# Where the last, ragged columns of the softmax denominator are summed in a block-causal attention kernel on eight cores

**Profile.** How to read it: one execution, slowest core, us unless ns; L and a number is a source line. 1 busy time by engine, 2 the same in 40 slices (tenths; PEclk the granted TensorE clock), 3 DMA queues, 4 the chain that set the end, 5 groups by cost and what they waited for, 6 DMA issues and landing times.

```text
span 721.7 us, 12773 instructions; the slowest of 8 cores (696.6 to 721.7 us)
## 1 busy us (share of the span) xinstructions
PE 663.2 (92%) x4313; PEld 371.2 (51%) x4313; DVE 401.4 (56%) x695; ACT 404.0 (56%) x640; POOL 67.8 (9%) x93
## 2 busy tenths in 40 slices
PE   0799868999999999999999899999999999999993
PEld 0345536766666644465564465464464464444441
DVE  0546343533553678657556664866766774334352
ACT  2236331240685888786578887787898862222221
POOL 2504020560010100100020000000000000000000
PEclk9999999999999999999999999999999999999997
DMA  8999999492059001828020001057039652512221
GB/s 182 217 250 221 196 208 176 104 168 45 0 96 183 9 5 30 157 50 207 0 64 23 1 2 33 1 100 151 16 49 191 229 188 77 175 59 95 81 89 63
DMA packets 19554, 75.61 MB, mean 105 GB/s; under 512 B 3208, under 2 KB 5320, under 8 KB 16784
## 3 DMA queue, kind: packets, MB, share of 16 engines
q0 software_dynamic: 9728, 44.86, 33.7%
q1 hardware_dynamic: 9744, 29.75, 12.1%
HBM read 100.05 MB, written 8.91 MB: 151 GB/s over the span
## 4 chain that ended last, share of the span: by engine, by line
PE 75%; DMA 10%; ACT 4%; issue 4%; DVE 3%; POOL 1%; POOLq 1%; SPq 0%; DVEq 0%; ACTq 0%
PE psd L705 75%; DMA w_r<-wmk 7%; DMA xs_r<-xu 3%; ACT pmb_r L670 2%; ACT rim_r L670 1%; POOLq L1925 1%; DVE acc_r L673 1%; POOL xs_r L211 1%; POOL w_r L211 0%; ACT V_r L687 0%; DVE accb_r L673 0%; POOLq L1924 0%; DVE p_r L673 0%; SPq L211 0%; DVE xo_r L673 0%
## 5 line engine op out<-in xcount | busy, mean ns | idle before, releaser
L705 PE MATMUL psd<-x_r,w_r 128*128 128x448 bf16 (+2 forms) x1344 | 215.3, 318 | 5.6 <-DVE kmT_r L673 3.1
L705 PEld LDWEIGHTS psd<-x_r,w_r 128*128 128x128 bf16 x1344 | 130.6, 98 | 84.2 <-issue 12.3
L670 ACT ACTIVATE pmb_r<-psd 128x768 bf16<-128x768 f32 (+3 forms) x156 | 129.0, 880 | 19.5 <-PE psd L705 17.5
L705 PE MATMUL psd<-Qn_r,K_r 128*128 128x256 bf16 (+3 forms) x400 | 81.6, 306 | 1.9 <-ACT pmb_r L670 1.0
L705 PE MATMUL psd<-pmb_r,V_r 128*128 128x256 bf16 (+3 forms) x400 | 70.8, 304 | 3.1 <-ACT pmb_r L670 2.4
L670 ACT ACTIVATE junk_r<-xo_r 128x512 f32<-128x512 f32 x34 | 21.4, 629 | 85.9 <-DVE xo_r L673 83.2
L705 PE MATMUL psd<-wo_r,gA_r 128*128 128x512 bf16 (+1 forms) x288 | 64.3, 379 | 1.2 <-ACT pmb_r L670 1.2
L705 PE MATMUL psd<-x_r,wkv_r 128*128 128x512 bf16 (+2 forms) x192 | 35.6, 346 | 24.2 <-DVE x_r L694 19.9
L673 DVE TENSOR_TENSOR p_r<-pmb_r,pmb_r 128x896 bf16<-128x896 bf16 (+2 forms) x64 | 38.7, 608 | 23.6 <-ACT pmb_r L670 19.6
L673 DVE TENSOR_TENSOR xo_r<-psd,xo_r 128x512 f32<-128x512 f32 x34 | 23.4, 689 | 49.5 <-PE psd L705 49.5
L705 PEld LDWEIGHTS psd<-pmb_r,V_r 128*128 128x128 bf16 x400 | 37.2, 98 | 25.3 <-issue 9.6
(11 more groups left out here) (147 smaller groups left out, 901.0 us busy)
## 6 DMA issues: line engine op xcount, KB each, us to landing
w_r<-wti POOLq DMA_DIRECT2D x28, 512.0 KB, 15.2
wo_r<-wo POOLq DMA_DIRECT2D x4, 2048.0 KB, 17.9
xo_r<-xo SPq DMA_DIRECT2D x8, 1024.0 KB, 12.3
out<-xo_r SPq DMA_DIRECT2D x14, 512.0 KB, 2.7
xs_r<-xu POOLq DMA_DIRECT2D x4, 1024.0 KB, 10.5
w_r<-wmk POOLq DMA_DIRECT2D x8, 512.0 KB, 33.9
x_r<-xu POOLq DMA_DIRECT2D x4, 1024.0 KB, 10.5
xs_r<-xu POOLq DMA_DIRECT2D x4, 768.0 KB, 28.5
```

Source lines behind the costliest of these rows:

```text
L670: self.P.op("act", lambda e: e.activation(out=out, in_=in_, func=func, **kw), reads, writes, 0.19 + n / 1200.0)
L705: ins = e.matmul(out, lhsT=l, rhs=r, start=s0, stop=s1, skip_group_check=True)
```

**Old kernel.**

- median of 3 runs: 724.28 us
- the profiled execution: 723.23 us
- its span, slowest core (core 2, role 1): 721.7 us
- core 6 (role 1): 720.5 us
- cores 0 and 4 (role 0): 704.0, 699.5 us
- cores 3 and 7 (role 2): 706.0, 700.7 us
- cores 1 and 5 (role 3): 696.6, 700.0 us
- core 2, PE (TensorE products) busy: 663.2 us, 92%
- core 2, DVE (VectorE) busy: 401.4 us, 56%
- core 2, ACT (ScalarE) busy: 404.0 us, 56%
- core 2, chain that ended last, share of PE: 75%
- core 2, 240 to 595 us: PE waited for ACT, tile `pmb`: 5.6 us in 9 waits
- the same, PE waited for DVE, tile `accb`: 1.5 us in 3 waits

**Computes.**

```python
def block(args):
    qn, qp, b = args
    q_chunk = (b * QUERY_BLOCK + jnp.arange(QUERY_BLOCK)) // CHUNK
    s = (jnp.einsum('bqhd,bkhd->bhqk', qn, k_nope)
         + jnp.einsum('bqhd,bkd->bhqk', qp, k_pe)).astype(jnp.float32) * scale
    mask = k_chunk[None, :] <= q_chunk[:, None]  # block-causal over chunks
    s = jnp.where(mask[None, None], s, NEG)
    p = jax.nn.softmax(s, axis=-1).astype(v.dtype)
    return jnp.einsum('bhqk,bkhd->bqhd', p, v)
```

**Modification.** For roles 0 and 1 the diagonal pieces are no longer added into `acc` on VectorE. Each is kept with its offset in `self.odd`, and `close` sums it over the partitions with a product of its own into the columns of the PSUM bank that hold the block's sum, after the product of `accb`. Roles 2 and 3 are as before.

```diff
+ON_PE = (0, 1)
...
                     self.cp(a[:, :, 0:w], pb[:, :, o:o + w], [pbp], [ap], 2 * w)
                     used[0] = True
+                elif self.role in ON_PE:
+                    self.odd.setdefault(key, []).append((pb, pbp, o, w, c0))
                 else:
                     piece(pb, pbp, o, w, c0)
...
         h, hp = self.accb.pop((p, bq))
         k = self.ps2()
-        self.mm([(self.pf(k + i, 0, W), self.ones, h[:, i, :], True, True, W) for i in range(2)], [self.onesp, hp],
-                [self.PS[k], self.PS[k + 1]], "sum")
+        odd = self.odd.pop((p, bq), [])
+        lst = []
+        for i in range(2):
+            lst.append((self.pf(k + i, 0, W), self.ones, h[:, i, :], True, not odd, W))
+            for j, (x, _, o, w, c0) in enumerate(odd):
+                lst.append((self.pf(k + i, c0, c0 + w), self.ones, x[:, i, o:o + w], False, j == len(odd) - 1, w))
+        self.mm(lst, [self.onesp, hp] + [x[1] for x in odd], [self.PS[k], self.PS[k + 1]], "sum")
...
-        self.tree, self.acc, self.accb, self.wcols, self.rim = {}, {}, {}, {}, {}
+        self.tree, self.acc, self.accb, self.wcols, self.rim, self.odd = {}, {}, {}, {}, {}, {}
```

**Predicted.** The prediction took TensorE on core 2 (role 1) to bound the kernel. From 724.3 us it added 5.5 us of products and took off 2.3 us of idle time: 727.5 us, range 721 to 732.

**After the run.** About level: a run takes 0.36% less time than it did.

The changed kernel took 721.54 us, the median of 9 runs, beside 724.17 us for the kernel before on the same chip; the ratio is 0.9964, with a 95% interval from 0.9952 to 0.9977. That is 2.6 us faster.

A forecast was written before the change was run, and what follows sets the result against it.

The forecast's parts named there:

- TensorE is the bound of role 1: Attention stage, core 2: TensorE is busy 56.4 of 60, 56.5 of 60 and 67.5 of 70 us, so added products lengthen the path.
- the price of the products, 5.5 us: TensorE, role 1: 48 added products of 128, 256 and 384 columns cost about 5.5 us, all on the path.
- VectorE's additions ran beside a busy TensorE: VectorE, role 1: nearly all of the 14.4 us of removed diagonal additions and four small copies overlapped TensorE's work.
- of the 9.7 us of idle time I credit 2.3 us: Late attention windows, TensorE: a shorter chain to the block's sum and evictions taken by VectorE give back 2.3 us.
- The rival: Attention stage: VectorE takes many K and V evictions, most of 9.7 us idle goes, products hide, 720 us; chance of faster 0.15.
- role 0 has room: Role 0 gets some 7 us more of products but has 17 us of slack, so it will not set the end.

**Why the prediction was wrong.**

The forecast was 727.5 us, slower by 3.2 us, and the kernel became 2.6 us faster (724.17 to 721.54 us, ratio 0.9964, 0.9952 to 0.9977). The time lies inside the stated range of 721 to 732 us, and on the other side of no change.

**The main cause.** In the attention stage, additions of diagonal pieces stood at the head of VectorE's chain to the block's summed tile, which the sum product waits for. Without them, VectorE starts the last addition of that chain 2.9 us after the block's last exponential where it was 8.5 us (first block, core 2), and the kernel's scheduler, which makes the whole order anew, puts the first sum product 13.7 us behind the stage's first product with V where it stood at 20.2 us. In that order TensorE waits 4.0 us in the stage where it waited 10.1 us, and the stage is 4.2 us shorter although it holds the added products. The change without its products took 717.59 us beside 723.09 us (ratio 0.9924, 0.9900 to 0.9948): 5.5 us is what the removal gives. The products take 2.9 us of it back, and 2.6 us is left.

**Right: TensorE is the bound of role 1, and products put on it are paid.** With the products added to the kernel before and nothing else changed, it took 728.27 us beside 723.09 us (ratio 1.0070, 1.0052 to 1.0089).

**Mis-sized: the price of the products, 5.5 us.** It was made from the busy time of whole groups, and its own terms add up to 5.2 to 6.6 us. The starts of the added products in the trace give 0.33, 0.16 and 0.05 us a head and block, 4.3 us for the 48. Timed, they cost 5.1 us in the old order (3.8 to 6.4) and 2.9 us in the new one (0.9 to 4.9). The two intervals overlap, so it is not shown that they cost less in the new order; the medians put 2.6 us of the forecast's miss here.

**Right as far as it went: VectorE's additions ran beside a busy TensorE.** With 20 of the 24 additions of role 1 cut to 4 columns a head and the order kept, VectorE had 7.3 us less of them, the stage shortened by 0.5 us and the kernel took 721.98 us beside 723.09 us.

**The step that failed: "of the 9.7 us of idle time I credit 2.3 us".** This was the gain from the removed additions, and it measured 5.5 us, 3.2 us more than the credit. TensorE's idle time from 400 to 590 us on core 2 fell by 4.8 us, from 9.7 to 4.9 us, with the products already in it, and the stage without the products is 7.0 us shorter than before. The credit was read off who ended the waits: mostly the exponentials of ScalarE, so VectorE seemed innocent. But those waits were not spread over the stage. All 20 of them lay within 5 us of a sum product, and they went, most of them, with the order in which sum, reciprocal, exponentials and products with V met on ScalarE and TensorE there. That order followed from how late the plan expected VectorE: with the additions kept, the scheduler puts the sums back where they were. An engine can be named in few waits and still have shaped the order that has them.

**The rival was named with the wrong mechanism.** The strongest way to a faster kernel was said to be evictions of K and V moving from ScalarE to VectorE, at 720 us. Four evictions of V did move. With all of them bound to ScalarE again the kernel took 720.79 us beside 722.77 us (ratio 0.9974, 0.9954 to 0.9993), and the stage was as short (205.9 us). So evictions of V are not the cause. One eviction of K, 0.8 us of ScalarE's work, had moved too and was not put back, so its part is not shown. A gain of over 0.5% had a chance of 0.15; the measured gain is 0.36%, within 0.5%, which had 0.43.

**Neither half does it alone.** With additions and products together and the order made anew, the kernel took 725.97 us beside 723.09 us, and the sum product was back at 20.2 us. With 20 of 24 additions cut in the old order it gained 1.2 us (0.1 to 2.4). With the order of the changed kernel and VectorE's work put back in one clump before each sum it took 728.41 us beside 722.77 us, with 5.1 us of waits for the summed tile. So it is shown that the gain needs the additions gone from the chain and an order made for that. It is not shown which part of the new order does it. In the four kernels of low waits for ScalarE the sum product is placed early (at 13.7 us, and 15.5 us where VectorE delays it), in the four others it is at 20.2 us; but the orders differ in other places too, also ahead of this stage, and the sum product was not moved by itself.

**Right: role 0 has room.** Its two cores went from 704.0 and 699.5 us to 710.7 and 709.6 us in the profiled executions, and stayed below role 1. The slack is smaller than it looks: in one other run of the changed kernel core 0 took 719.3 us, 0.3 us less than core 2.

**What to carry to other kernels.**

Where the order of all engines is computed from costs, price a removed operation in two ways: in the old order, by who waits for it, and in the chain it stood in, by how much earlier the end of that chain can now be placed. Here most of the additions cut in the old order gave 1.2 us, and all of them gone with an order made for it 5.5 us. When TensorE's waits bunch at one kind of place, such as the end of a block, ask what fixes the order there, even if the releaser named is another engine; and before adding products on a full TensorE, count columns, since starts in the timeline price them and busy time of overlapping groups does not.

**What the runs showed that was not expected.**

**A part of the stage's gain is lost ahead of the stage.** The attention stage of the changed kernel is 4.2 us shorter, the kernel 2.6 us. The order was made anew for the whole program, and around 160 us TensorE now waits twice for VectorE's tile `qsw`, which belongs to another group of heads. Timeline of TensorE, core 2 after:

```profile
159.01 1.91 PE L707 MATMUL psd<-xm_r,w_r 128*128 128x256 bf16 x16 [0.88 <-DVE qsw_r L675]
161.66 3.19 PE L707 MATMUL psd<-x_r,w_r 128*128 128x448 bf16 x16 [0.75 <-DVE qsw_r L675]
```

These two waits, 1.6 us together, are in both cores of role 1 of all four kernels whose first sum is early, and in none of the other four. They are the size of what is missing, 4.2 - 2.6 = 1.6 us here and 7.0 - 5.5 = 1.5 us in the kernel without additions and products. They were not removed by themselves, and stage and time differ by as much (3.6 and 5.1 us) where the products were added in the old order, which has no such wait; so this is a likely reading, not a shown one.

**A wait with no releaser.** In the changed kernel TensorE does two products of role 1 and then waits 5.5 us with nothing to wait for that the profile shows. Timeline of TensorE at the start, core 2 after:

```profile
19.64 1.01 PE L707 MATMUL psd<-x_r,wkv_r 128*128 128x512 bf16 x2 [19.64 <-DVE x_r L696]
26.12 4.14 PE L707 MATMUL psd<-x_r,wkv_r 128*128 128x512 bf16 x12 [5.46 <-issue]
```

This wait for issue is in both cores of role 1 of the changed kernel and of the two kernels built on its order (with V evictions on ScalarE, and with additions put back), 4.6 to 6.8 us. It is in neither core of the kernel before or of the other four variants, although one of those (additions and products together) has as many products. What it costs at the end is not shown. In the two traces of core 2 it costs nothing: TensorE starts on the first 64 products 0.8 us later after the change than before, and on the products behind them also 0.8 us later (40.9 and 40.1 us), because before the change it waited for weights there (0.6 and 3.3 us) and took 1.6 us longer for the products. Over all records the first product with V of the attention stage starts at 384.0 to 389.4 us in the six that have the wait (mean 386.2) and at 380.1 to 386.6 us in the ten that have not (mean 383.5). The cause of the wait was not tested. The Trainium skill, page "Runtime: NRT & Kernel Launch", section "Instruction fetch mechanics", says that a taken branch whose target is not in the current window forces a fetch before execution goes on; the kernel's source branches to its role's code ahead of these products, but no run here shows the fetch itself.

**How well a stage repeats.** From the first to the last product with V, the two cores of role 1 agreed to 0.1 us in seven of the eight kernels (in the last, 213.7 and 215.1 us), while spans of these cores differed by up to 4.8 us in one profiled execution.
